# State updates of a gated linear attention on all 128 partitions, from keys padded with zeros per head

**Profile.** The page is one execution under the profiler, slowest core; times in us unless marked ns, Lnnn a source line. Parts: engine busy times, 40 slices in busy tenths (PEclk is TensorE's granted clock), DMA queues, the critical chain, the costliest instruction groups (busy, mean ns, idle before and its releaser), DMA issues.

```text
span 2372.7 us, 30546 instructions; the slowest of 8 cores (2357.2 to 2372.7 us)
## 1 busy us (share of the span) xinstructions
PE 1888.4 (80%) x10256; PEld 902.1 (38%) x10256; DVE 730.3 (31%) x1010; ACT 1061.8 (45%) x1944; POOL 74.1 (3%) x88
## 2 busy tenths in 40 slices
PE   5286658677889699999998387875559899999995
PEld 4033323223333244444443166662223344444443
DVE  1134651101113430505041711115655412323223
ACT  3064537475776332323132266667876323232312
POOL 0000000000000000000000300000000000000000
PEclk6597778778889799999999599998769999999998
DMA  9799999994012244344333000010012333333344
GB/s 182 66 109 140 107 119 105 105 105 53 1 54 89 72 153 142 125 142 142 142 142 142 1 1 2 2 54 1 1 48 111 126 124 144 133 150 125 142 154 148
DMA packets 85225, 231.62 MB, mean 98 GB/s; under 512 B 10561, under 2 KB 61010, under 8 KB 65362
## 3 DMA queue, kind: packets, MB, share of 16 engines
q1 hardware_dynamic: 31506, 179.54, 22.5%
q0 software_dynamic: 53568, 50.13, 20.3%
HBM read 271.35 MB, written 57.72 MB: 139 GB/s over the span
## 4 chain that ended last, share of the span: by engine, by line
PE 68%; ACT 11%; DMA 7%; DVE 6%; issue 5%; SPq 1%; another core or an unknown queue 1%; POOL 1%; ACTq 0%; DVEq 0%; POOLq 0%
PE bank L579 19%; PE bank L557 19%; PE bank L475 5%; DMA arena<-mixT 4%; PE bank L954 4%; PE bank L938 2%; PE bank L1092 2%; PE bank L899 2%; DMA arena<-x 2%; PE bank L399 1%; PE bank L1043 1%; ACT sqt L410 1%; PE bank L1030 1%; PE bank L735 1%; PE bank L1069 1%
## 5 line engine op out<-in xcount | busy, mean ns | idle before, releaser
L557 PE MATMUL bank<-hT,wbuf 128*128 128x512 bf16 x2048 | 447.3, 381 | 27.8 <-DMA wbuf<-wsb 21.9
L579 PE MATMUL bank<-mixT,wbuf 128*128 128x512 bf16 x2048 | 453.0, 383 | 0.0
L563 DVE TENSOR_TENSOR mixT<-ftmp 128x512 bf16<-128x512 f32 x256 | 177.0, 692 | 598.6 <-PE bank L557 544.5
L557 PEld LDWEIGHTS bank<-hT,wbuf 128*128 128x128 bf16 x2048 | 201.2, 98 | 271.5 <-issue 33.8
L579 PEld LDWEIGHTS bank<-mixT,wbuf 128*128 128x128 bf16 x2048 | 202.2, 99 | 245.0 <-issue 9.5
L561 ACT ACTIVATE ftmp<-bank 128x512 f32<-128x512 f32 x256 | 153.0, 598 | 316.1 <-PE bank L557 246.4
L430 ACT ACTIVATE sqt<-bank 128x512 bf16<-128x512 f32 x128 | 76.4, 597 | 450.1 <-PE bank L579 359.4
L945 ACT ACTIVATE arena<-bank,ncum_p 128x512 bf16<-128x512 f32 (+1 forms) x320 | 178.3, 630 | 57.5 <-PE bank L943 38.4
L954 PE MATMUL bank<-arena 128*128 128x512 bf16 (+1 forms) x320 | 133.5, 425 | 46.9 <-ACT arena L945 21.4
L938 PE MATMUL bank<-arena 65*128 65x512 bf16 (+1 forms) x320 | 125.0, 421 | 42.9 <-DMA arena<-mixT 42.9
L475 PE MATMUL bank<-mixT,wbuf 128*128 128x512 bf16 x512 | 126.8, 395 | 3.2 <-ACT arena L432 3.2
(11 more groups left out here) (167 smaller groups left out, 2069.2 us busy)
## 6 DMA issues: line engine op xcount, KB each, us to landing
wbuf<-wsb SPq DMA_DIRECT2D x154, 1024.0 KB, 5.9
wsb<-w_up POOLq DMA_DIRECT2D x16, 1024.0 KB, 45.0
wsb<-w_dn POOLq DMA_DIRECT2D x16, 1024.0 KB, 38.9
wsb<-w_in POOLq DMA_DIRECT2D x10, 1024.0 KB, 38.7
arena<-x SPq DMA_DIRECT2D x16, 512.0 KB, 13.0
out<-arena SPq DMA_DIRECT2D x16, 512.0 KB, 7.2
wsb<-w_out POOLq DMA_DIRECT2D x4, 1024.0 KB, 36.6
wsb<-w_in POOLq DMA_DIRECT2D x2, 512.0 KB, 35.0
```

The costliest lines, as they stand in the source:

```text
L557: S.pe(lambda e, bk=bk, slot=slot, c=c, f4=f4: e.matmul(banks[bk][:, :], lhsT=wbuf[slot][:, c, f4 * 128:(f4 + 1) * 128], rhs=hT[:, c, blk] ...
L563: S.dve(lambda e, bk=bk, f=f: e.tensor_tensor(out=uT[:, f, :], in0=rl[bk], in1=rl[bk], op=ALU.mult), r=[R_rl[bk]], w=[R_u[f]])
L579: S.pe(lambda e, bk=bk, slot=slot, f8=f8, f=f, m4=m4, fg=fg: e.matmul(banks[bk][:, :], lhsT=wbuf[slot][:, f8, m4 * 128:(m4 + 1) * 128], rh ...
```

**Timings so far.**

| what | value |
|---|---|
| median of 3 runs | 2374.62 us (2371.79 to 2591.66) |
| the profiled execution: time, span of its slowest core | 2374.21 us, 2372.7 us |
| TensorE matmul, VectorE, ScalarE busy, share of span | 80%, 31%, 45% |
| chain that ended last, by engine | PE 68%, ACT 11%, DMA 7%, DVE 6%, issue 5% |
| stretch 196 to 327 us, the mixer's tiles | PE 83.55, DVE 80.37, ACT 64.42 us busy; granted clock 0.78; DMA engines busy 1.01 |

**Computes.**

```python
CHUNK = 64; GLA_HEADS = 4; GLA_DK = 64; GLA_DV = 128      # T = 2048 frames, 32 chunks

def gla_mixer(q, k, v, r, a_low, w_a_up, b_a, norm_w):
    log_a = jax.nn.log_sigmoid((a_low @ w_a_up + b_a).astype(f32)) / GLA_GATE_TAU
    log_a = log_a.reshape(B, nc, CHUNK, GLA_HEADS, GLA_DK)
    cum = jnp.cumsum(log_a, axis=2)
    total = cum[:, :, -1]
    k_dec = kc * jnp.exp(total[:, :, None] - cum)
    inc = jnp.einsum('bcshk,bcshv->bchkv', k_dec, vc)
    def step(state, inp):
        dec, add = inp
        state = dec[..., None] * state + add
        return state, state
    _, states = lax.scan(step, init, (jnp.moveaxis(jnp.exp(total), 1, 0), jnp.moveaxis(inc, 1, 0)))
    o = jnp.einsum('bcthk,bchkv->bcthv', qc, states)
    ...
```

**Modification.** The decayed keys of a tile get a tile of four 128-column blocks, one per head, instead of two shared ones: in each block the 64 columns of the other head of the pair hold zeros, which are written once at the start. The product that forms them becomes two instructions. The increments of the two heads of a pair are now added up in one PSUM region of 128 columns (`start` on the first, `stop` on the second). Since the zero columns add nothing, the region holds each head's increment on that head's own 64 partitions, and one instruction updates both heads of a pair. To make room, the staging tile `wa_f` moves into an existing temporary.

```diff
-            wa_f = car.take([256], F32, parts=32)
+            wa_f = ftmp[0][0:32, 0:256]
...
-            kdec = [car.take([256], BF16) for _ in range(2)]
+            kdec = [car.take([2, 2, 128], BF16) for _ in range(2)]
...
+            R_waf = R_ftmp[0]
...
+            for _s in range(2):
+                S.pool(lambda e, _s=_s: e.memset(kdec[_s][:, :, :, :], 0.0), w=[R_kdec[_s]])
...
-                S.dve(lambda e: e.tensor_tensor(out=kdec[s], in0=banks[0][:, 0:256], in1=tmpE[s], op=ALU.mult),
-                      r=[R_bank[0], R_tmpE[s]], w=[R_kdec[s]])
+                for hh in range(2):
+                    S.dve(lambda e, hh=hh: e.tensor_tensor(
+                        out=kdec[s][:, :, hh, hh * 64:(hh + 1) * 64],
+                        in0=banks[0][:, 0:256].rearrange("p (a b c) -> p a b c", a=2, b=2)[:, :, hh, :],
+                        in1=tmpE[s].rearrange("p (a b c) -> p a b c", a=2, b=2)[:, :, hh, :], op=ALU.mult),
+                        r=[R_bank[0], R_tmpE[s]], w=[R_kdec[s]])
...
-                            banks[bki][:, hd * 128:(hd + 1) * 128], lhsT=kdec[s][rows, pr * 128:(pr + 1) * 128],
-                            rhs=v_bf[s][rows, hd * 128:(hd + 1) * 128], start=True, stop=True),
+                            banks[bki][:, pr * 128:(pr + 1) * 128], lhsT=kdec[s][rows, pr, hh, :],
+                            rhs=v_bf[s][rows, hd * 128:(hd + 1) * 128], start=(hh == 0), stop=(hh == 1)),
...
-                    for hh in range(2):
-                        hd = 2 * pr + hh
-                        pp = slice(hh * 64, (hh + 1) * 64)
-                        S.dve(lambda e, pr=pr, hd=hd, pp=pp: e.scalar_tensor_tensor(
-                            out=S32[pp, pr, :], in0=S32[pp, pr, :], scalar=dec[pp, pr, cg:cg + 1],
-                            in1=banks[bki][pp, hd * 128:(hd + 1) * 128], op0=ALU.mult, op1=ALU.add),
-                            r=[R_S32, R_decs[tt], R_bank[bki]], w=[R_S32])
+                    S.dve(lambda e, pr=pr: e.scalar_tensor_tensor(
+                        out=S32[:, pr, :], in0=S32[:, pr, :], scalar=dec[:, pr, cg:cg + 1],
+                        in1=banks[bki][:, pr * 128:(pr + 1) * 128], op0=ALU.mult, op1=ALU.add),
+                        r=[R_S32, R_decs[tt], R_bank[bki]], w=[R_S32])
```

More of the change, by code:

```diff
@@ L635, in build_program @@
             R_gate, R_t1 = R_ftmp
-            R_wk, R_qg, R_aaug, R_waf, R_wab, R_gnw, R_S32 = ares(7)
+            R_wk, R_qg, R_aaug, R_wab, R_gnw, R_S32 = ares(6)
+            R_waf = R_ftmp[0]
             R_decs = ares(NT)
@@ L639, in build_program @@
             R_o32s = [ares(4), ares(4)]
-            seed([R_wk, R_qg, R_aaug, R_waf, R_wab, R_gnw, R_S32], j)
+            seed([R_wk, R_qg, R_aaug, R_wab, R_gnw, R_S32], j)
             seed(R_decs + R_tmpE + R_L + R_kdec + R_vbf + R_Sbf + R_o32s[0] + R_o32s[1], j)
@@ L773, in b2_inc @@
                         hd = 2 * pr + hh
-                        S.pe(lambda e, pr=pr, hd=hd: e.matmul(
-                            banks[bki][:, hd * 128:(hd + 1) * 128], lhsT=kdec[s][rows, pr * 128:(pr + 1) * 128],
-                            rhs=v_bf[s][rows, hd * 128:(hd + 1) * 128], start=True, stop=True),
+                        S.pe(lambda e, pr=pr, hh=hh, hd=hd: e.matmul(
+                            banks[bki][:, pr * 128:(pr + 1) * 128], lhsT=kdec[s][rows, pr, hh, :],
+                            rhs=v_bf[s][rows, hd * 128:(hd + 1) * 128], start=(hh == 0), stop=(hh == 1)),
                             r=[R_kdec[s], R_vbf[s]], w=[R_bank[bki]])
```

**Forecast.** VectorE was taken to hold about half of the tiles, TensorE's projections and the exponentials 0.6 us behind. 3 to 4 us plus the last tile's 1.8 made about 5 of 2374.6 us: 2369.5 us, range 2362 to 2377.

**After the run.** Faster: a run takes 0.64% less time than it did.

The changed kernel takes 2361.65 us (median), the kernel before 2377.99 us in the same series. The ratio is 0.9936 with a 95% interval of 0.9918 to 0.9954, which is 15.2 us of 2377.99 and lies within 2%. In some executions two or four cores run at a lower granted clock and take longer; medians include these executions, while ratios and their intervals leave them out.

What follows compares the result with a forecast made beforehand.

Steps and rivals of the forecast that it cites:

- an update of full height costs what one of half height costs: Gated linear attention's state updates on VectorE: 64 full-height ones replace 128 half-height ones, each keeping about 346 ns.
- the two-part key product gives back about 0.25 us per tile: Decayed keys on VectorE: one 425 ns product becomes two of about 0.3 us, costing about 0.25 us per tile.
- the steady tile of 5.56 us at full clock gains 0.3 to 0.4 us: Undisturbed mixer tiles: the next limit, TensorE's projections then exponentials, stands 0.6 us behind VectorE; less 0.25 us, 0.3 to 0.4.
- 3 to 4 us from the steady tiles: Mixer tiles held by VectorE, about half of all, each gaining 0.3 to 0.4 us, together 3 to 4 us.
- the last tile gives about 1.8 us: Last mixer tile: with no keys behind it, it gives its whole VectorE saving of 1.8 us.
- the tiles at a lower granted clock gain nearly nothing: Earlier mixer tiles, at a lower granted clock: the chain runs through TensorE's projections, so they gain nearly nothing.
- some gain goes back into DMA waits of the next stage: Stage after the mixer: it waits for on-chip transfers under fully busy DMA engines, so some gain may return; no size given.

**Why the prediction was right in its sign and too small by a factor of three.**

The main cause of the gain is VectorE's time in the state updates, which held every kind of tile of this mixer but the first tile. With the change complete but each update split into two half-height ones again, the mixer's stretch took 134.9 us instead of 115.2, mean of the 8 cores (134.0 without two cores that never reached full clock there); the kernel before took 130.1. With half of the old updates left out of the kernel before, and nothing else, the stretch took 110.5 us and the kernel's ratio was 0.9927 (0.9869 to 0.9985), where the change has 0.9936.

- **Right: an update of full height costs what one of half height costs.** 346 ns at 64 partitions and 346 ns at 128, so 44.3 us of updates became 22.2 us.
- **Right: the two-part key product gives back about 0.25 us per tile.** It measured two times 291 ns, 0.69 us as a pair against 0.42 us for the single one. A steady tile took 5.19 us with the pair and 4.93 us in the kernel with the single product and half of the updates.
- **Right: the steady tile of 5.56 us at full clock gains 0.3 to 0.4 us, since exponentials and TensorE's projections stand close behind VectorE.** It went from 5.56 to 5.19 us, and VectorE now waits 1.20 us in it for ScalarE.
- **Right in the amount, partly by luck: 3 to 4 us from the steady tiles.** Half of 16 tiles at 0.3 to 0.4 us is 2.4 to 3.2 us, not 3 to 4. With each of the 8 steady tiles counted at its fastest core, they took 45.4 us before and 41.5 after, so by this count VectorE's time gave 3.9 us. Five of them gave the 0.37 us; the other three (2, 6 and 10) had taken 5.92, 5.91 and 5.75 us at full clock, and gave 0.6 to 0.7 us.
- **Right: the last tile gives about 1.8 us.** It gave 1.9 (12.18 to 10.30 us), since no key product of a next tile follows and the updates lead straight to the outputs.
- **Wrong: the tiles at a lower granted clock gain nearly nothing.** I took the low clock (0.78 over the stretch) as a given of the earlier tiles. It was partly an effect of VectorE's work. The 8 steady tiles took 48.4 us before and 42.6 after on the mean, so beside the 3.9 us above they gave 1.9 us because fewer of them ran at a low clock. Over 6.3 us were 22 of 64 steady tiles before and 5 after. With half of the old updates left out it was 1, and with the change complete but half-height updates 31 (21 of 48 on the six cores that reached full clock). With full-height updates only in tiles 0, 4, 8 and 12, the tiles just behind the last three, themselves unchanged, fell from 6.97 to 5.82 us at a granted clock of 1.00. In that kernel the low clock partly moved on: the tiles after them, 6 and 10, rose by 0.6 and 0.7 us. Which tile loses the clock, and why, stays open.
- **Missing: the three tiles behind a normalisation.** They are among the tiles that were to gain nearly nothing, and with the next three they are the largest part of the miss, 7.5 of 15.0 us. VectorE comes to them late, from 3 us of normalising, and then eight updates, two copies and the key product stand in one queue, so the whole saving counts. With TensorE's gaps filled and its clock near full (0.94 and 1.00), such a tile went from 7.71 to 6.05 us, which is 1.66 us where four updates less at 0.44 us and a product longer by 0.27 us make 1.5. Unfilled they gave 3.6 us in all. The gain is less than filled because TensorE at its low level, 1.2 GHz, is the next limit there: in the changed kernel one such tile with a granted clock of 0.64 took 7.78 us, TensorE was busy for 6.38 us of it, and VectorE waited 1.17 us before the next key product.
- **Missing: the three tiles that end with a normalisation.** Their output follows updates, copy, output matmul and ScalarE's copy, as in the last tile. They gave 3.9 us, about 2.3 of them on the fastest cores (three times 11.97 to 11.21 us). With full-height updates in these tiles and the last one only, the three took 11.21 us on the fastest cores too, and 11.90 on the mean, against 12.50 with half-height updates everywhere.
- **Not borne out: that some gain goes back into DMA waits of the next stage.** Everything behind the stretch took 2037.6 us before and 2037.5 after, mean of the cores.

The sum as predicted was 3 to 4 us for steady tiles and 1.8 for the last. The sum as measured is 5.8 (steady), 3.6 (behind a normalisation), 3.9 (with one), 1.9 (last), less 0.3 in tile 0, together 15.0 us (the parts are rounded), beside 15.2 us by the ratio of the kernels.

Could the clock have been the whole cause? No. Extra matmuls in TensorE's gaps raised the granted clock over 195 to 325 us of core 5 from 0.78 to 0.89 in the kernel before, yet that kernel's ratio was 1.0004 (0.9959 to 1.0049). The changed kernel with the same fill still ran the stretch in 114.9 instead of 131.0 us. The fill did not remove the low clock in the steady tiles, so a kernel with the clock held at full everywhere was not measured. The Trainium skill, in "TensorE: Matmul & The Clock Gate", section "What's actually happening", says that the low clock is the default state and activity releases it. By that rule, the trace agrees: in the filled kernel before, a tile with TensorE busy for 4.63 of 7.71 us came before one at 0.62, and in the filled changed kernel, one with 4.58 of 6.05 us before one at 1.00. It agrees only in this direction, as on five of that kernel's eight cores a tile of the same 6.05 us came before one at 0.75.

**What to carry to other kernels.**

Count the instructions of a small serial update, not its bytes: if an instruction covers half of the partitions, a layout that lets it cover all of them halves its time, even at the price of zero columns in a matmul and of a split product elsewhere. When a stage repeats in tiles, cost every kind of tile on its own (steady, behind and with a normalisation, last), because the engine that is just short of the limit in one is the limit in another. And do not take a low TensorE clock as a given of a stretch: ask what TensorE waited for just before, since a shorter wait may give back the clock as well. Count the low-clock tiles of the whole stretch then, as the low clock may only have moved to another tile.

**What was not expected of the hardware.**

- A low clock can show in the tile behind the one with the idle time: in the kernel before with filled gaps, the clock was 0.94 in the tile in which TensorE idled, and 0.62 in the next, which took 7.65 instead of 5.56 us.
- Filling TensorE's gaps with 512-column matmuls moved the low-clock tiles instead of removing them. The tiles behind a normalisation fell from 8.19 to 7.69 us, those after them rose from 6.39 to 7.49 us, and the stretch took 131.0 against 130.1 us.
- After the change, in a steady tile, the trace names a copy on ScalarE as what released the increment matmuls, although the key product had ended 0.24 us before them and the values 0.49 us. In the kernel with half of the old updates left out, a product shorter by 0.27 us made the tile shorter by 0.26 us (5.19 to 4.93), so it was the product that they waited for.
